# Key blocks of cross attention spread over later projections in an eight-core decoder layer

## What was changed

The two d blocks are now alone. The four c blocks each begin later: c0 goes among o0 and o1, c1 among o2 and o3, c2 among x0 and x1, c3 among x2 and x3. `MEM_FROM` moves with c0. The scratch output of c's sums of squares goes to the tile `eights` and no longer to `logit`. The waits for the shared banks are no longer written for one order: `banks_free` waits for every reader of what was asked of them so far.

```diff
-SEGMENTS = ("k0 k0", "k1 q0 q1 k1 q0 q1", "v0 u0 v0 u0 v1 u1 v1 u1", "d0 d1 c0 d0 c0 d1",
-            "o0 c1 o1 o0 c1 o1", "o2 c2 o3 o2 c2 o3", "c3 x0 x0 c3 x1 x1",
-            *(f"{b} {b}" for b in ("x2", "x3", "y0", "y1", "y2", "y3", "w0", ...)))
+SEGMENTS = ("k0 k0", "k1 q0 q1 k1 q0 q1", "v0 u0 v0 u0 v1 u1 v1 u1", "d0 d1 d0 d1",
+            "o0 o1 c0 o0 c0 o1", "o2 c1 o3 o2 c1 o3", "c2 x0 x0 c2 x1 x1", "x2 c3 x2 x3 c3 x3",
+            *(f"{b} {b}" for b in ("y0", "y1", "y2", "y3", "w0", ...)))
...
-        MEM_FROM = AT["d0", 3]
+        MEM_FROM = AT["o0", 3]
...
+            c_junk = eights[:].rearrange("p (b a) h t -> p b (a h t)", b=2)
...
-                            dve.tensor_tensor_reduce(junk[:, m], k_m[:, b % 2, m], k_m[:, b % 2, m], 1.0, 0.0, ALU.mult, ALU.add,
+                            dve.tensor_tensor_reduce(c_junk[:, m], k_m[:, b % 2, m], k_m[:, b % 2, m], 1.0, 0.0, ALU.mult, ALU.add,
...
+            asked = {"c": 0, "x": 0, "ctx": 0}
+
+            def banks_free():
+                for s, n in ((c_out_a, asked["c"]), (c_out_d, asked["c"]), (x_exp, asked["x"]), (x_ctx_g, asked["ctx"])):
+                    if n:
+                        pe.wait_ge(s, n)
...
                 if kind == "c" and r == 5:
                     pe.wait_ge(c_ready, 2 * b + 2)
-                    if b:
-                        pe.wait_ge(c_out_a, b)
-                        pe.wait_ge(c_out_d, b)
-                    if b == 3:
-                        pe.wait_ge(x_exp, 1)
+                    banks_free()
+                    asked["c"] += 1
...
                     if r == 7:
                         pe.wait_ge(xq_ready, b + 1)
-                        pe.wait_ge(c_out_a, 4 if b else 3)
-                        pe.wait_ge(c_out_d, 4 if b else 3)
-                        if b:
-                            pe.wait_ge(x_exp, b)
+                        banks_free()
+                        asked["x"] += 1
...
                         if n == 0:
                             pe.wait_ge(x_pT_out, b + 1)
-                            pe.wait_ge(c_out_a, 4)
-                        if n == 1:
-                            pe.wait_ge(x_ctx_g, b)
+                        banks_free()
+                        asked["ctx"] += 1
```

More of the change, by code:

```diff
@@ L52 @@
 PICKS = ROUNDS * TOPK
-SEGMENTS = ("k0 k0", "k1 q0 q1 k1 q0 q1", "v0 u0 v0 u0 v1 u1 v1 u1", "d0 d1 c0 d0 c0 d1",
-            "o0 c1 o1 o0 c1 o1", "o2 c2 o3 o2 c2 o3", "c3 x0 x0 c3 x1 x1",
-            *(f"{b} {b}" for b in ("x2", "x3", "y0", "y1", "y2", "y3", "w0", "w1", "w2", "w3", "p0", "p1", "pause", "p2", "p3")))
+SEGMENTS = ("k0 k0", "k1 q0 q1 k1 q0 q1", "v0 u0 v0 u0 v1 u1 v1 u1", "d0 d1 d0 d1",
+            "o0 o1 c0 o0 c0 o1", "o2 c1 o3 o2 c1 o3", "c2 x0 x0 c2 x1 x1", "x2 c3 x2 x3 c3 x3",
+            *(f"{b} {b}" for b in ("y0", "y1", "y2", "y3", "w0", "w1", "w2", "w3", "p0", "p1", "pause", "p2", "p3")))
 STEPS, _next = [], {}
@@ L1129, in side @@
                         pe.wait_ge(xq_ready, b + 1)
-                        pe.wait_ge(c_out_a, 4 if b else 3)
-                        pe.wait_ge(c_out_d, 4 if b else 3)
-                        if b:
-                            pe.wait_ge(x_exp, b)
+                        assert asked["c"] > b and asked["x"] == b
+                        banks_free()
+                        asked["x"] += 1
                         for c in range(4):
```

## The program it belongs to

```python
def reference(x, mem, ...):                       # x, mem: (1, 256, 2048)
    z = rmsnorm(h) @ w_in                         # 2048 x 5120: u, v, q, k, vd
    out_sgu = u * (causal(sgu_w) @ rmsnorm(v) + sgu_b)
    out_diff = diff_attention(rmsnorm(q), rmsnorm(k), vd, lam, rel_bias)
    h = h + concat(out_sgu, rmsnorm(out_diff)) @ w_out          # 2048 x 2048
    # cross attention, 4 heads of 512
    q = rmsnorm(rmsnorm(h) @ w_cq)                # 2048 x 2048
    k, v = split(rmsnorm(mem) @ w_ckv)            # 2048 x 4096, k normed by head
    h = h + (softmax(q @ k.T * 512 ** -0.5) @ v) @ w_co         # 2048 x 2048
    # PEER: product keys pick 16 experts for each of 8 heads of a token
    q = rmsnorm(h) @ peer_wq                      # 2048 x 2048
    idx, g = top16(q, keys)
    return h + sum(g * gelu(rmsnorm(h) @ U[idx]) * V[idx])
```

## Where the time went without the edit

| What | Before |
|---|---|
| time, median of 3 runs | 656.47 us (656.25 to 656.6) |
| profiled execution, its own time | 656.6 us |
| its span on the slowest core | 654.8 us (cores: 651.0 to 654.8) |
| TensorE busy | 463.8 us, 71% |
| VectorE / ScalarE / GpSimd busy | 261.2 / 164.7 / 131.7 us |
| moved, mean rate | 216.96 MB, 331 GB/s |
| rates of the 40 slices of the span | 229 in the first, 206 in the last, 310 to 348 between |
| chain that ended last, by engine | DMA 71%, TensorE 16%, VectorE 6% |
| transfer of 1,024 KB, issue to landing | 12.4 us for w_ckv and w_out, 12.5 for w_cq |

### Profiler output for the unedited kernel

One profiled execution on the slowest core, in us unless ns is written; L12 is line 12 of the kernel. 1 busy time (PEld: TensorE's weight loads), 2 busy tenths in 40 slices (PEclk: granted clock), 3 DMA queues, 4 the chain that ended last, 5 costly groups with the idle time before them and its releaser, 6 DMA issues.

```text
span 654.8 us, 6829 instructions; the slowest of 8 cores (651.0 to 654.8 us)
## 1 busy us (share of the span) xinstructions
PE 463.8 (71%) x2670; PEld 259.8 (40%) x2670; DVE 261.2 (40%) x434; ACT 164.7 (25%) x272; POOL 131.7 (20%) x120
## 2 busy tenths in 40 slices
PE   4999698999999899899998576772553333242333
PEld 3776366778766567455663112230230000000000
DVE  2643576346652433331210000152766443534333
ACT  3536256346733233224211001030011000000000
POOL 2203200010000101100000000003753464555541
PEclk9999789999999999889999576795565555555555
DMA  8999999999999999999999999999999999999995
GB/s 229 345 345 328 318 322 348 338 341 343 335 335 340 343 344 338 322 342 342 340 345 327 342 337 344 342 341 326 310 338 346 340 342 336 332 346 339 333 341 206
DMA packets 31056, 216.96 MB, mean 331 GB/s; under 512 B 3741, under 2 KB 3749, under 8 KB 5168
## 3 DMA queue, kind: packets, MB, share of 16 engines
q1 hardware_dynamic: 21168, 146.74, 66.2%
q0 software_dynamic: 9856, 69.79, 31.5%
HBM read 216.24 MB, written 0.27 MB: 331 GB/s over the span
## 4 chain that ended last, share of the span: by engine, by line
DMA 71%; PE 16%; DVE 6%; issue 3%; POOL 1%; ACT 1%; SPq 1%; POOLq 0%; DVEq 0%; ACTq 0%
DMA raw<-in_w_in 14%; DMA raw<-in_w_ckv 10%; DMA raw<-in_w_co 8%; DMA raw<-in_w_out 8%; DMA raw<-in_peer_u,index 7%; DMA second<-in_peer_u,index 5%; DMA place<-in_peer_u,index 5%; PE ps L1015 4%; DMA raw<-in_peer_wq 4%; DMA place<-in_peer_v,index 3%; DMA raw<-in_w_cq 2%; DMA second<-in_peer_v,index 2%; DMA third<-in_peer_v,index 2%; PE ps L1096 2%; DMA raw<-in_peer_v,index 2%
## 5 line engine op out<-in xcount | busy, mean ns | idle before, releaser
L643 DVE TENSOR_TENSOR w_lo<-raw,w_hi 128x1024 fp32r<-128x1024 f32 x64 | 78.5, 1238 | 72.2 <-ACT w_hi L459 71.0
L999 PE MATMUL ps<-w_hi,hn_hi 128*128 128x512 f32 x224 | 93.7, 418 | 1.3 <-DVE w_lo L643 1.1
L1001 PE MATMUL ps<-w_hi,hn_lo 128*128 128x512 f32 x224 | 88.9, 397 | 0.0
L1000 PE MATMUL ps<-w_lo,hn_hi 128*128 128x512 f32 x224 | 88.8, 397 | 0.0
L459 ACT ACTIVATE w_hi<-raw 128x1024 fp32r<-128x1024 f32 x64 | 67.0, 1058 | 63.9 <-PE ps L1001 30.7
L1015 PE MATMUL ps<-raw,hg 128*32 128x512 f32 x384 | 70.8, 694 | 11.7 <-DMA raw<-in_peer_wq 11.0
L1015 PE MATMUL ps<-raw,stat 128*32 128x512 f32 x256 | 46.9, 728 | 16.1 <-DMA raw<-in_w_co 16.0
L423 POOL TENSOR_TENSOR sqo<-h 128x128 f32<-128x128 f32 x8 | 3.6, 456 | 260.3 <-DVE h L713 260.3
L618 ACT ACTIVATE act_u<-act_u 128x1 f32<-128x1 f32 x32 | 6.5, 204 | 184.5 <-DVE act_u L767 184.5
L999 PEld LDWEIGHTS ps<-w_hi,hn_hi 128*128 128x128 f32 x224 | 43.3, 193 | 22.2 <-issue 8.9
L1041 PE MATMUL ps<-four,y 128*128 128x32 f32 x192 | 30.6, 309 | 27.7 <-ACT y L502 27.7
(11 more groups left out here) (216 smaller groups left out, 535.0 us busy)
## 6 DMA issues: line engine op xcount, KB each, us to landing
raw<-in_w_in SPq DMA_DIRECT2D x39, 1024.0 KB, 12.8
raw<-in_w_ckv SPq DMA_DIRECT2D x32, 1024.0 KB, 12.4
raw<-in_w_out SPq DMA_DIRECT2D x16, 1024.0 KB, 12.4
raw<-in_w_cq SPq DMA_DIRECT2D x16, 1024.0 KB, 12.5
raw<-in_w_co SPq DMA_DIRECT2D x16, 1024.0 KB, 12.9
raw<-in_peer_wq SPq DMA_DIRECT2D x16, 1024.0 KB, 12.4
natural<-in_mem POOLq DMA_DIRECT2D x2, 1024.0 KB, 11.6
natural<-in_x_rows SPq DMA_DIRECT2D x3, 512.0 KB, 13.7
```

What stands on the lines that cost most here:

```text
L643: TT(w_lo[:, at], raw[:, at], w_hi[:, NTH_UNIT[b, r] % NH].bitcast(F32), ALU.subtract).then_inc(lo_done, 1)
L999: pe.matmul(o, sh, wh, start=(k == 0), stop=False)
L1000: pe.matmul(o, sh, wl, start=False, stop=False)
L1001: ins = pe.matmul(o, sl, wh, start=False, stop=(k == KC - 1))
```

## Timing with the edit

The edit cost 2.2% of the run time.

| What | Before | After |
|---|---|---|
| time, median of all runs | 656.40 us (12 runs) | 679.49 us (11 runs) |
| lowest and highest run | 655.72 and 668.24 us | 667.69 and 687.57 us |
| ratio to before (95% interval) | 1 | 1.0225 (1.0201 to 1.0249) |
| profiled execution | 656.6 us | 680.58 us |
| spans of the eight cores in it | 651.0 to 654.8 us | 661.4 to 678.8 us |

In ten of the eleven runs of the changed kernel some pairs of cores had a lower mean granted clock (0.71 to 0.77) and ended later than the others, so the median of all runs overstates what every core loses; the ratio rests on the four shortest runs, and the only one without such a pair, 667.69 us, is 1.7% above before.

A forecast was written before the change was run, and what follows sets the result against it. The prediction took the transfers to bound the stretch. About 1 us gained from c0's waits and 1 us lost to held issues of y summed to no change, 656.3 us, with 654.7 to 658.5 us expected.

The forecast's parts named there:

- the sum: Whole stretch: 1 us gained from c0's waits, 1 us lost ahead of y0, hence no change, 656.3 us.
- the lag of TensorE ahead of y0: Just before y0: c3 now ends there, so TensorE's lag grows from about 16 to about 26 us behind the landing.
- the gain from c0's waits: Among the d blocks: with c0 gone, the queue's waits for places mostly vanish, gaining about 1 us.
- the price of transfers issued late: At y: issues held some 4 us cost about 1 us, as those of c0 were said to.
- the ring: Ahead of y0: covers eleven transfers of 3.1 us, 34 us, less 12.4 us of landing, about 22 us.
- the transfers bound the kernel: Whole stretch: DMA engines always busy, bytes unchanged; only transfers below their best rate or issued late can move the end.
- the waits of 7.8 us: Queue waits before the change, put down to c0 standing among the d blocks, where TensorE is already behind.
- a c block's surplus of TensorE time falls later: Before y0: a c block takes TensorE 22.5 us against 12.4 us of queue, and that difference now falls there.
- a dip to 335 GB/s from 170 to 190 us: Against about 344 GB/s in good slices: 0.5 us in 20, so about 1 us over the whole stretch.
- idle time in the o blocks and a fallen clock: Strongest way to slower: TensorE idles, its clock drops, the lag before y0 drains transfers, about 659.5 us; chance of slower 0.25.

## Review

### Why the prediction was wrong

I forecast no change, 656.3 us within 654.7 to 658.5, and the kernel became 2.25% slower. The place of the harm was in the sum, the lag of TensorE ahead of y0. Three of its terms failed: the gain from c0's waits was not there, the lag was put too small, and the price of transfers issued late was put at a quarter of what it is.

**Main cause.** Two things add up. c3, a heavy block with three products for each chunk, now ends just before y0; and the splits of its first weights, asked for twelve steps ahead, hold up all side work on VectorE until they land. So from 270 us on TensorE has more to do than the transfers allow it time for, until the ring of eleven 1,024 KB places is full and the transfers starve. The queue that issues them waits 44.7 us between 290 and 350 us for places that TensorE has not freed (before 1.2 us), the rate there is 272 GB/s where it was 342, and that is 12 us of transfers. The time from the issue of y0's first transfer to its first use tells how far TensorE is behind; the ring covers 34 us (eleven times 3.1 us). In brackets behind it the range over the execution's cores, for the changed kernel over the four at the usual clock:

| Kernel | issue to first use of y0 | ratio to before |
|---|---|---|
| before | 28.9 us (24.2 to 28.9) | 1 |
| changed | 43.9 us (43.5 to 43.9) | 1.0225 |
| changed, splits at most two steps ahead | 37.3 us (33.7 to 37.3) | 1.0072 |
| changed, c3 with one product of three | 30.5 us (30.1 to 30.5) | 1.0015 |
| changed, c1 and c2 packed, c3 where it was before | 32.4 us (29.3 to 33.7) | 1.0029 (0.9968 to 1.0089) |
| changed, c3's halves eight and twelve steps earlier (a slower chip) | 36.1 us (35.4 to 37.8) | 1.0029 |

**That the transfers bound the kernel, and only late issues or a low rate could move the end: right.** The whole loss lies in 60 us in which issues were late; from 90 to 290 us the mean rate is 339 GB/s after and 338 before.

**That the waits of 7.8 us were c0's and would go, for 1 us: wrong.** They were waits for the places of v1, a heavy block that stands ahead of the d blocks: 7.5 us of them lie between 135 and 145 us, and c0's first product runs at 149.52 us. In the changed kernel six of the eight cores still have 7.4 to 9.5 us of them. The rate from 170 to 190 us, from which the gain of 1 us was read, stayed at 335 GB/s, so nothing was gained.

**The lag ahead of y0, put at 26 us behind the landing (38 us behind the issue): mis-sized.** It was 43.9 us behind the issue. I counted only that a c block's surplus of TensorE time falls later, and that part held: with the splits limited to two steps ahead the lag was at most 37.3 us. What I put at nothing is a wait in program order: after c2's end ScalarE and VectorE turn at once to the split of c3's first units, now twelve steps ahead, and all side work queues behind them. VectorE stood 11.79 us in front of a transfer that had not landed, x0's normalization could not run, TensorE idled 7.05 us and then ran at a granted clock of 0.50, the lower of its two levels (1.2 GHz), from 275 to 280 us. That the splits also block is visible in the code (`lo_up_to` runs before the side work of its step) and in the trace before, where VectorE idles 6.94 us in front of the split at 262.13 us. With that limit on the splits the loss fell from 2.25% to 0.72%, and the same edit in the kernel before gave a ratio of 1.0006. The Trainium skill, PSUM — Partial Sum Buffer, section Engine vs sequencer instructions, says that "ScalarE/VectorE/GpSimdE queues are strict FIFO"; this trace agrees, with those 11.79 us.

**The price of held issues, put at a quarter (4 us held, 1 us lost): wrong, and the step that costs the forecast most.** I set 7.8 us of waits against a dip to 335 GB/s from 170 to 190 us. But the waits lie from 135 to 145 us, where the rate was 342 GB/s (130 to 150 us), and in the dip the queue waited for no place at all; the price came from two things that have nothing to do with each other. Three waits, none over 5.1 us, were covered by the four transfers under way. For y's sixteen transfers the issues are held fourteen times within 60 us, 21.0 us for places of c3 and 23.7 us for places of x and y blocks, and the queue runs at TensorE's pace. There the price is about one for one: 3.3 us beyond the ring's 34 us with the limited splits came with 0.72% (4.7 us), 9.9 us beyond it in the changed kernel with 9 to 11 us on the four cores. This is a rough measure: with the limited splits one core stood only 0.5 us beyond and still moved 316 GB/s from 290 to 350 us, not 340. With my own lag of 38 us, 4 us beyond the ring, that price would have given about 4 us slower; with the measured lag and the price of a quarter it would have given 2.5 us. So the price is the larger of the two errors.

**That idle time in the o blocks and a fallen clock would be the way to slower (659.5 us): half right.** The clock did fall after idle time, behind the d blocks (0.80 from 150 to 170 us) and again at x0 (0.57 from 270 to 280 us), and the lag ahead of y0 did drain the transfers. But idle time and low clock alone cost nothing that can be measured here: with two thirds of c3's products left out the idle time (4.66 us) and the low clock (0.83 from 270 to 290 us) were still there and the ratio was 1.0015.

**Open:** how much the spread of c0, c1 and c2 costs by itself. With c1 and c2 packed and c3 back where it was, the interval reaches from 0.9968 to 1.0089; with all three spread and only c3 moved ahead, on another chip, it ends at 1.0049. Open too is what the low clock adds to the held splits, as no run parts the two.

### What to carry to other kernels

In a streamed kernel the place of a heavy block is priced by one difference: the time from issue to first use just behind it, against what the ring covers. In this kernel lags up to that limit cost nothing clear of noise, and beyond it the time grew by about what the lag was over. When work is spread out, look at every look-ahead that counts in units and not in steps: as the gaps between its units grow, it makes in-order engines wait for data that is not needed yet, and all other work behind it waits too. Before a wait is given a price, see at what time it lies and whose places it is for: the waits priced here lay ahead of the block that they were put down to, and ahead of the dip that was to be their cost. And a few isolated waits that the transfers under way cover say nothing of a wait that repeats at every transfer.

### What was unexpected of the hardware

Some cores of the changed kernel ran for over 100 us at a granted clock of about 0.81, between the two levels, and hardly idled. Core 1 (span 678.8 us), windows:

```profile
230.00:260.00 30.00, 30.00 (x138) 21.99 (x136) 12.94 (x19) 9.83 (x12) 4.09 (x6) 0.81 0.94 308
260.00:290.00 30.00, 29.18 (x150) 17.23 (x150) 10.55 (x21) 10.11 (x17) 0.00 (x0) 0.81 0.99 312
290.00:350.00 60.00, 60.00 (x294) 41.45 (x286) 15.68 (x31) 18.38 (x28) 0.00 (x0) 0.78 0.67 229
```

Where the transfers wait for TensorE, such a clock costs transfers too: 229 GB/s from 290 to 350 us, where core 2 of the same run had 272, and y0 used 53.6 us after its issue instead of 43.9 us. The Trainium skill, TensorE: Matmul & The Clock Gate, section Seeing it yourself (in Part 1), names a peak-current limiter that takes a whole die to 13/16 of the clock. The granted clock of 0.81 agrees with that figure. And the kernel before took 656.4 and 657.9 us in two sets of runs and 667.2 us in a third, on another chip; that is more than most of what was compared here, so only ratios within one set of runs are worth reading.
